# A hybrid decoder layer on eight cores: norm sums and merge sums on VectorE, eight halvings in the top-k search, new orders of all engines

### Which function is being tuned?

```python
D_MODEL, BATCH, SEQ, D_FF = 1024, 8, 2048, 2816
N_HEADS = IDX_HEADS = 8;  HEAD_DIM = IDX_DIM = 64;  TOPK_MAX = 256;  POOL_WINDOWS = (2, 4, 8, 16)

x = x + 0.5 * swiglu(rms_norm(x, ffn1_norm), w1, w3, w2)      # (silu(h @ w1) * (h @ w3)) @ w2

z = rms_norm(x, mix_norm) @ w_in
q, k, v, qi, ki, wi, u, g_attn, g_pool = split(z)
q, k = rope(rms_norm(q)), rope(rms_norm(k));  qi, ki = rope(qi), rope(ki)
# for each block of 128 queries:
score = sum_h wi[h] * relu(qi[h] . ki) * idx_scale            # causal
sel = top_k(score, 256)
y_attn = softmax(q . k[sel] * scale) @ v[sel]
y_pool = (trailing means of u over 2, 4, 8, 16 tokens, minus u) @ pool_w, scaled
merged = sigmoid(g_attn) * (y_attn @ proj_attn) + sigmoid(g_pool) * (y_pool @ proj_pool)
x = x + merged @ w_out

x = x + 0.5 * swiglu(rms_norm(x, ffn2_norm), w1, w3, w2)
```

### What was edited?

Three kinds of Pool instruction move to VectorE, 109 in all: the sums of squares of FFN blocks 1 to 7 (49), those of the mixing norms (28) and the sum of the two halves of the merge (32). `NIT` goes from 10 to 8: with `COUNT_ON_ACT` that takes one count from VectorE (the ninth) and one from ScalarE (the tenth) in each of the 14 tiles that are searched. `SILU` has 7 zeros in place of 71. All orders and the banks are new. Taken along the order of ScalarE, Silu and Exp alternate 28 times before and 46 times after.

```diff
-NIT = 10
+NIT = 8
...
-SILU = {n: s == "1" for n, s in enumerate("11001111100001111000011111111110011101110011110000011111111111111100011111111111011111111100000000001110110000011101111111111111111111001110000000000000000011000011110000010110")}
+SILU = {n: s == "1" for n, s in enumerate("11011111111111111111111111111111111111111111111111111111111111111100011111111111111111111111101111111011111111111111111111111111101111111111111111111111111111111111111111111111")}
 ORDER = {
     "pe": (
-        "ddeeeeeeeeeeeeeeeeeeeeeeeeeeeeeeeeeeeeeeeeeeeeeeeeeeeeeeeeeeeeeeeeeeeeeeeeeeeeeleeeeeeeeeeeeeeeeeeeeeeeeeeeddeeeeeeeeeeeeeeeeeeeeeeeeeeeeeeeeeeegegeee"
+        "ddeeeeeeeeeeeeeeeeeeeeeeeeeeeeeeeeeeeeeeeeeeeeeeeeeeeeeeeeeeeeeeeeeeeeeeeeeeeeeeeeeeeeeeeeeeeeeeeeeleeeeeedeeeeeeeeeeeedeeeeeeeeeeeeeeeeeeeeeeeeeggeee"
...
         def summed(fb, n):
 
-            return (g_fa, 7 * fb - 7 + n) if fb else (v_fa, n)
+            return v_fa, 7 * fb + n
...
@@ vector engine
-                elif kind == "fs" and step[1] == 0 and step[2]:
-                    j = step[2]
-                    e.wait_ge(a_fsq, j + 1)
+                elif kind == "fs" and step[2]:
+                    fb, j = step[1:]
+                    e.wait_ge(a_fsq, 8 * fb + j + 1)
                     if j >= 2:
-                        e.wait_ge(v_fa, j - 1)
+                        e.wait_ge(*summed(fb, j - 1))
                     e.tensor_tensor(out=nacc, in0=nacc, in1=nsq[j % 2], op=ALU.add).then_inc(v_fa, 1)
...
+                elif kind == "ms" and step[2]:
+                    ch, j = step[1:]
+                    e.wait_ge(a_msq, 8 * ch + j + 1)
+                    if j >= 2:
+                        e.wait_ge(v_ma, 7 * ch + j - 1)
+                    e.tensor_tensor(out=macc, in0=macc, in1=msq[j % 2], op=ALU.add).then_inc(v_ma, 1)
...
+                elif kind == "mg":
+                    m = step[1]
+                    if m % 8 == 0:
+                        if m < 24:
+                            e.wait_ge(p_qT, m // 2 + 8)
+                            e.wait_ge(p_qiT, indexed(m // 2 + 7))
+                        else:
+                            e.wait_ge(p_yp, 16)
+                    e.wait_ge(v_m2, m + 1)
+                    e.wait_ge(v_m1, m + 1)
+                    e.tensor_tensor(out=mg[:, m % 8, :], in0=half_a(m), in1=half_p(m), op=ALU.add).then_inc(v_mg, 1)
...
@@ gpsimd
-                elif kind == "fs" and step[1] and step[2]:
...
-                    e.tensor_tensor(out=nacc, in0=nacc, in1=nsq[j % 2], op=ALU.add).then_inc(g_fa, 1)
...
-                elif kind == "ms" and step[2]:
...
-                    e.tensor_tensor(out=macc, in0=macc, in1=msq[j % 2], op=ALU.add).then_inc(g_ma, 1)
...
-                elif kind == "pp" or kind == "pa":
...
-                    e.tensor_tensor(out=mg[:, m % 8, :], in0=half_a(m), in1=half_p(m), op=ALU.add).then_inc(g_mg, 1)
```

More of the change, by code:

```diff
@@ L126, in ffn_norm @@
                 need = [("wo", c, j)] if k else [("xl", c)]
-                yield need + ([("fs", fb, j - 2)] if j >= 2 else []), ("fs", fb, j), [("act", 0.62)] + ([("pool", 1.35) if fb else ("dve", 0.72)] if j else []), None
+                yield need + ([("fs", fb, j - 2)] if j >= 2 else []), ("fs", fb, j), [("act", 0.62)] + ([("dve", 0.72)] if j else []), None
             yield [("fs", fb, 7)], ("fr", fb), [("pe", 1.0), ("dve", 0.3), ("pool", 1.1)], (1, 1)
@@ L143, in mix_in @@
                 need = [("d", BLOCK_OF[0, c], j, 5)] + ([("p2", 4 * c - 1), ("i2", 4 * c - 1), ("q3", 4 * c - 1)] if c else [])
-                yield need + ([("ms", c, j - 2)] if j >= 2 else []), ("ms", c, j), [("act", 0.62)] + ([("pool", 1.3)] if j else []), None
+                yield need + ([("ms", c, j - 2)] if j >= 2 else []), ("ms", c, j), [("act", 0.62)] + ([("dve", 0.72)] if j else []), None
             yield [("ms", c, 7)], ("mr", c), [("pe", 1.0), ("dve", 0.3), ("pool", 1.1)], (1, 1)
@@ L274, in merge @@
                     first += [("ga", m), ("lm", LOAD_AT[31 + d // 4, 3])]
-                last = [("pool", 1.4)]
+                last = [("dve", 0.72)]
                 yield first + ([("pp", m)] if c > 1 else []), ("pa", m), [("pe", 4 * MM), ("dve", 0.72)] + (last if c > 1 else []), (1, 1)
@@ L312 @@
 ORDER = {
     "pe": (
-        "ddeeeeeeeeeeeeeeeeeeeeeeeeeeeeeeeeeeeeeeeeeeeeeeeeeeeeeeeeeeeeeeeeeeeeeeeeeeeeeleeeeeeeeeeeeeeeeeeeeeeeeeeeddeeeeeeeeeeeeeeeeeeeeeeeeeeeeeeeeeeegegeee"
-        "eeeggeggeeeeeeeeeeggeeeaggjjjdeeeegejeeedeeajjahjeeeeeeekeeleeeeeaaeeeejeeeeeheeheeeeeaeaekeeeeeeekelheeeeeeaehbekeeeeeebbeeeeeeeeeeeebbeeeeeekeeheeee"
-        "lhebekhebeeeeeeeekeeebkeeheeeeeeehekeekgeegeeeeeeeeggggeeeeeeeeeeggeeeeeggaejjjejjeeeeggjeejeeaejaejeejgeejegjeeeeeaeejaeeeejeejeeejejeeeeeaaeeljgejee"
@@ L317 @@
[L317 to L324, removed]
@@ L325 @@
-        "ekeekhheeeekekhheeeekkcccciiiicciiiiiiiiiiiiddeeeeeeeeeeeeeeeeeeeeeeeeeeeeeeeeeeeeeeeeeeeeeeeeeeeeeeeeeeeeeeeeeeeeeeeeeeeeeeeeeeeeeeeeeeeeeeeeeeeeeeee"
+        "ddeeeeeeeeeeeeeeeeeeeeeeeeeeeeeeeeeeeeeeeeeeeeeeeeeeeeeeeeeeeeeeeeeeeeeeeeeeeeeeeeeeeeeeeeeeeeeeeeeleeeeeedeeeeeeeeeeeedeeeeeeeeeeeeeeeeeeeeeeeeeggeee"
+        "eeeeggggeeeeeeeeeeeeggaggjejjejeeeedeeeegeeajajheeeeeleeeedjeeeeeaeajhkeeeeeeeeeeheeeeeeeaaeeeekkeeeleheheeeekeeaebeeeeebbheeeeekeeeeeebeebeeeeeeeeebe"
+        "eeebekeleeeheeheebeeeeeekeekhheeeeeekekgeegeeeeeeeggggeeeeeeeeeggeeeeggjjjaeeeejegeeejjgeeejjaaeejeeegjeejgeejeeeajjaeeejeeeeejeeeeeeejeeeaejjaeelgeee"
@@ new lines @@
+        "eeeeeeejeaiijhiiiiihiiiikjheiiijkikihjiejhkieelhiekjiiieieijiieihieiiiijjeeieijjiikhkiihiekhjkihebeeklkehheebeeeeebeekeeehdebekhbeekhedeeekhbbkeeeheee"
+        "eekelebkeheeheeekeekheeeehekhegkehgeeeekheeggggekeheekkeeeeggeaeeegeegejeejeeejeggjaeejajejgeegjejdeeeeejjedeejejeejgeejaajjeeeeeeeejjeeeeejjeeeeeejaa"
+        "eeejjeeeeejeeeeeejaiiiileiliieiejjeiiiiejhjieijeieieihjiijiijeiikihikhjiikhjeeijjekekiihjeehekehjiejjekekhelelejkeehjeeeeejheeekekjheeheeekhjekeheeeee"
+        "ekhjiekeheeekehekeeeiheeeeeeeeekeeleeelkhiieeeiheeeeeeeieekeehiekeeehieeeeekekeeeeeehibeekhheeekebheeebekheeekheeedkheebeeebeeeeeedeeeklekeebeleeeehhb"
@@ new lines @@
+        "eeeeeeekkeehheeeeekkbheeeeeeeeeeeekhheeeeeeeeekekeeehheeeeeeeeeekhkhgkhgekeekeeeggggeeeeeeeeeggaeegejgejjjeeeejejeggaaeejjeeeeeeejgegjaajeeeejjejecjee"
+        "ejejceaajceeecceejjecjceejcecjceccejejecaecjeejejcgjijjiclelijeijjehiehieijeieeejjeeeeejjieeeiieejjeieejieekhjieejeeeeekjhekheejjeikhkehejekjheejekejh"
+        "eekjheejekehjeekjhekejhejekleklejiejheeheeeeeejekekhheeeeejkhjikhikhkijikihhikhijkhikhbkhkhbbkkdllhdhkkhbhbekheeekheeeeeeekeeekhheeeebeeeeebeeeekeeehe"
+        "ekeeeeeeekhheeeeebeeeceeeeceeeeecceekkeheeeecehcececceeeekheeeckhekeekleeeeeeceeelehhececeekkhheeeekeehceeeekeeeekehheeeekekehheeekekhheckeeeekehhecek"
@@ L326 @@
+        "ekehheeeckkchcceekeeeeeecciiiiciiiciiiiiiiiiddeeeeeeeeeeeeeeeeeeeeeeeeeeeeeeeeeeeeeeeeeeeeeeeeeeeeeeeeeeeeeeeeeeeeeeeeeeeeeeeeeeeeeeeeeeeeeeeeeeeeeeee"
         "eeeeeeeeeeeeeeeeeeeeeeeeeeeeeeee"
@@ L328 @@
     "act": (
-        "dddddddddEEEEEEEEEEEEEEgEEEEddEddddddlEEEggdggggggEgEEggggEddddgdgdEEddaggjjjEjjjEgjjdEajjjahjEjjkElffEafaEfjjffEEhhEafafEEkElhEahbfEEfbbfffbfbffhlhbk"
-        "bhbggghgggghgkEgEEggggEEEggEggajjjjEjjjjjjgjjgEjjaEjjajjjjEggfEjjfajjjjaffEjEjjffjjjEffaajjElgEjjfjEEjfaEjijfijjfjjihihfifihjjfjfjiihihjjlhEijjffEiifi"
-        "khijjfiijjjffdjjjfddhdjjhfdjjhhddldbhkfbfbhffbbhhffhhbffbhdlhhkbgggggghhgEghhEgEhgggghEkEdddgdgdddEaEggdjjjjEjgjjjjjgEjajajjjEjjgjjjjjgEjjjjEjjagjjadE"
@@ L332 @@
[L332 to L335, removed]
@@ L336 @@
-        "EEE"
+        "dddddddddEEEEEEEEEEEEEEEEddEEEEddEdgddEdggdgggggEggEgggEgdEEdddggddadgdjjljgjEEjjjEgEajjjajhEEjjlfEjfdEafafjkfEhEfEjhfEaakEElhhEaEbfEfbbfhffbfbfbbklhb"
+        "gghggghgghgkgEEgEgggEEgggEjjjgjjaEjjgjjEjjgjEjajjajjjgEjgjEfjjjEafjajjfjEjfjEjfjEfjEfjaEjjajjElfEfgjEajjifjjifihihfijijfhfijjijhjijhjlhEifjifikjjiEfji"
+        "fhiijjfjjfjddjjdhfdhdjjjhddhdblhhkffbbffbhhbffhdfhbbhlbkhgghggghgghghEhghEgggEghdEdkEgddgdagdgjEdjEjdjjjgEjgajjjjjaEgjjgjEjEjjjjjEjjjjjjEjgajjdajjEfEj"
@@ new lines @@
+        "jfjjEjjjfjjfajajEEjfjEjfEjjfjajiEjiljlfifEjjjifiijfjjijjhfijjfhjiijjjjfijihijhjjhjijjjjihhjjjhjjjijjhljljkhjjfjjhfjjhhfjfhhjfhfhfjjEhhEElEEklhdfEfhEfd"
+        "fEdhhEdfEfEEdEhbdhdhEfhEbdbhEEhhbEbEldEkEElbhhbhhhbhggghggghghghhhgEkEggggEEggagEjjgjjjEjjjgjjjajagjjEjjEjgjjajajjgEjEjEjjjcjjEjjjjjajacjffcEjjjfjjfcj"
+        "jEcjfjjcfjjjjfjcEjjjEajjgjcjijjljjljijEjjjjhhifjijfjEEjjjfjijjjfiEjjEjfjjjiEfjjhjjfjjhhjjjjihhjjhjjjjjjhhjjjjhjjjhjjhjjljkjljjhjfhfjjhhfjfhjjhfhjjfjdd"
+        "hhddhfddhhjbjdhhdkbbllhhdhhbbhhEEfEEhfhEbEEbfhEEfEhhEbcEEffEfEchchcEEEhhkcEEEllEchhchhhhhhhhchhhhhchkcccccccdddddddddEEEEEEEEEEEEEEEEEEEEEE"
@@ L337 @@
     ),
     "dve": (
-        "ddddddddddddddddeeEeEegegggeggeggeggeggEeggEeggEeggEeggegfeeeEeEefEeEeeeedddddddddeeeeeegeggggggggegegegggeegagjdgjjejjjjeajffaehjjjjjjEeEeafkafkeejje"
```

(72 more changed lines are left out.)

### What did one profiled run look like?

One profiled execution on the slowest core, in us unless ns is written; L12 is line 12 of the kernel. 1 busy time (PEld: TensorE's weight loads), 2 busy tenths in 40 slices (PEclk: granted clock), 3 DMA queues, 4 the chain that ended last, 5 costly groups with the idle time before them and its releaser, 6 DMA issues.

```text
span 1633.8 us, 25415 instructions; the slowest of 8 cores (1622.3 to 1633.8 us)
## 1 busy us (share of the span) xinstructions
PE 1488.3 (91%) x7088; PEld 645.1 (39%) x7088; DVE 1073.1 (66%) x1652; ACT 860.5 (53%) x1547; POOL 544.9 (33%) x689
## 2 busy tenths in 40 slices
PE   4988889999999999799999999888997799996999
...
GB/s 123 153 178 187 176 109 134 144 192 115 126 131 134 107 152 135 103 110 148 129 189 152 108 159 164 71 130 109 127 126 147 31 139 130 150 177 108 118 154 153
DMA packets 63062, 221.65 MB, mean 136 GB/s; under 512 B 7120, under 2 KB 7376, under 8 KB 62928
## 3 DMA queue, kind: packets, MB, share of 16 engines
...
## 4 chain that ended last, share of the span: by engine, by line
PE 65%; DVE 11%; issue 8%; ACT 7%; DMA 5%; POOL 3%; DVEq 0%; ACTq 0%; SPq 0%; POOLq 0%
PE pp L638 14%; PE pp L622 13%; PE pp L610 13%; PE pp L784 5%; PE pp L819 3%; DVE sc L1243 3%; PE pp L771 3%; PE pp L806 3%; PE pp L691 3%; DMA fw<-ffn_down 3%; ACT maskb L953 2%; PE pp L759 2%; DMA xs<-x 2%; ACT R L944 2%; PE pp L718 1%
## 5 line engine op out<-in xcount | busy, mean ns | idle before, releaser
L610 PE MATMUL pp<-hT,fw 128*128 128x512 bf16 x1408 | 350.5, 387 | 18.5 <-DVE hT L1089 9.1
L622 PE MATMUL pp<-hT,fw 128*128 128x512 bf16 x1408 | 345.7, 384 | 1.6 <-DVE gT L1105 1.1
L638 PE MATMUL pp<-gT,fw 128*128 128x512 bf16 x1408 | 331.1, 385 | 11.6 <-DMA fw<-ffn_down 9.3
L1404 POOL DMA_DIRECT2D fw<-ffn_up x176 | 97.1, 552 | 439.5 <-PE pp L622 344.3
L1243 DVE SCALAR_TENSOR_TENSOR sc<-R,wsgn,sc 128x512 f32<-128x512 f32 (+3 forms) x266 | 226.4, 870 | 13.9 <-ACT R L944 5.0
L944 ACT ACTIVATE R<-pp,wabs 128x512 f32<-128x512 f32 (+3 forms) x304 | 180.0, 635 | 60.2 <-DVE sc L1243 44.9
L610 PEld LDWEIGHTS pp<-hT,fw 128*128 128x128 bf16 x1408 | 135.1, 99 | 190.7 <-issue 44.1
L638 PEld LDWEIGHTS pp<-gT,fw 128*128 128x128 bf16 x1408 | 133.5, 99 | 188.0 <-issue 43.5
L622 PEld LDWEIGHTS pp<-hT,fw 128*128 128x128 bf16 x1408 | 135.2, 99 | 171.6 <-issue 23.3
L953 ACT ACTIVATE maskb<-sc,sm 128x384 bf16<-128x384 f32 (+13 forms) x98 | 128.3, 1309 | 24.7 <-DVE sm L1288 16.8
L1340 DVE TENSOR_TENSOR E<-E,mT 128x1024 bf16<-128x1024 bf16 x136 | 102.3, 762 | 51.7 <-ACT E L977 51.5
...
## 6 DMA issues: line engine op xcount, KB each, us to landing
fw<-ffn_up POOLq DMA_DIRECT2D x176, 512.0 KB, 6.9
...
```

The lines of the kernel that those rows point to most:

```text
L610: mm = e.matmul(bank(b), lhsT=wv[:, c, :], rhs=hT[:, c, :], start=c == 0, stop=c == 7)
L622: mm = e.matmul(bank(b), lhsT=wv[:, c, :], rhs=hT[:, c, :], start=c == 0, stop=c == 7)
L638: mm = e.matmul(bank(b), lhsT=fslot[i % FW_SLOTS][:, q % 16 * 128:q % 16 * 128 + 128], rhs=gT[:, f, :], start=f == 0, stop=f == 21)
L1404: e.dma_start(out=fslot[i % FW_SLOTS], in_=up_d[k][:, 2048 * j:2048 * j + 2048]).then_inc(d_fw[i % FW_SLOTS], 16)
```

### How fast was the old version?

| | before |
|---|---|
| time, median of 3 runs | 1640.18 us (1635.13 to 1641.73) |
| profiled execution: time, span of its slowest core | 1635.35 us, 1633.8 us |
| spans of the eight cores | 1622.3 to 1633.8 us |
| mean granted TensorE clock | 0.968 to 0.975 |
| TensorE busy | 1488.3 us (91%) |
| VectorE busy | 1073.1 us (66%) |
| ScalarE busy | 860.5 us (53%) |
| Pool busy | 544.9 us (33%) |

### What did the forecast say?

TensorE, busy 91% of the span, was taken as the bound, with only idle time and lowered clock to win back. Gains of 6, 1 and 6 us summed to -13 us, giving 1627 us, range 1606 to 1649.

### Faster or slower?

New time over old: 0.9561, so faster.

| | before | after |
|---|---|---|
| time, median of 4 runs | 1640.95 us (1635.13 to 1641.73, and one of 1803.88) | 1566.61 us (1565.79 to 1569.27) |
| ratio to before | | 0.9561, 95% interval 0.9532 to 0.9590 |
| profiled execution: time, slowest core | 1635.35 us, 1633.8 us | 1567.13 us, 1565.5 us |

The kernel is 4.4% faster, 74 us; 13 us were forecast. Some runs of any kernel here, like the one of 1803.88 us, are slow because the cores of a die are granted a lower clock; the medians take them in and the ratios leave them out, so that kernels are compared by the ratios. Head of the page of core 5, before and then after: span, and busy us of each engine with its share and count.

The account below looks back on a forecast made before the run.

Parts of the forecast that it names:

- Direction: Whole kernel: faster by over 0.5% given 0.60, within 0.5% 0.23, slower by over 0.5% 0.17.
- shorter searches at the last tiles: Searches of the last tiles: each about 4 us shorter, more at the widest tile; 6 us counted on the path.
- the last norm: At the last norm a sum takes 0.69 us on VectorE and not 1.30 on Pool: about 1 us gained.
- fewer waits for VectorE: In the crowded stretches TensorE waits less often for VectorE: some 6 us gained.
- The crowded stretches: Around 700 us and from 1240 to 1320 us, VectorE over 60% busy while TensorE loses time; some 6 us won back.
- VectorE's load: On VectorE: sums +75 us, silu passes -44, counts -21, small passes some -8; load stays about level.
- passes no longer slowed by Pool: Score passes took 1.17 us beside Pool arithmetic, 0.75 without; less Pool work should give VectorE some 10 us back.
- slower rival: Sums queue on crowded VectorE, table loads delay matmuls with v, TensorE's clock falls: 1655 us; slower by over 0.5% 0.17.

### Why was the prediction wrong?

**The cause, outright.** The change made the kernel 74 us faster mostly through the new engine orders, and these pay in full only with the sums off Pool. The new work in the old orders took 1635.0 us, a ratio of 0.9945 to the kernel before: 9 us of gain. The new orders on top of that work bring the ratio to 0.9561, a further 63 us. With the new orders and the sums put back on Pool the kernel took 1597.4 us, ratio 0.9716, which is 25 us slower, so that 25 of the 74 us hang on both; with the sums on Pool and also the tanh tiles of before (hidden tiles whose silu takes one more VectorE pass) 1608.2 us. On the same core TensorE's idle time fell from 145.5 to 93.2 us, and the same matmuls kept it busy 20.5 us less, at a mean granted clock of 0.980 in place of 0.968.

**Direction: right, for a small part of the reason.** The prediction summed 6 us for shorter searches at the last tiles, 1 us at the last norm and 6 us from fewer waits for VectorE: 13 us. What that sum priced is the work, and the work alone brought 9 us in the old orders and about 12 us in two kernels whose orders were made alike (ratios 1.0141 and 1.0067).

**The step that failed: it gave the new orders no term.** The sum priced moved, dropped and shortened work, and the new sequences of all engines, which the diff showed, entered it with nothing and without a reason. The case shows how much hangs on them: the very same work as in the kernel after, in orders placed by a simple model of durations, took 1654.1 us (ratio 1.0067), by the ratios 83 us more than the kernel after. The profile before showed what orders could win: 145.5 us of idle TensorE, of which one wait of 17 us stands at the start and the others are under 5 us, and by an estimate 52 us lost to the reduced clock. The prediction took 13 us out of these 198 us as its likeliest case and 34 us as its best.

**The crowded stretches: mis-sized, and for another reason.** The prediction had 6 us for fewer waits there, from a freer VectorE. Three waits alone (the product with v for the masked E, the transposes for the normed q, the score matmuls for a free bank) went from 31 to 10 us. With the new work in the old orders they stayed at 31 us, so the orders removed them. Over all of TensorE's waits, the new orders took 23 us from those that VectorE ended (82.7 to 59.4 us) and 23 us from those that ScalarE ended (30.1 to 7.1 us).

**VectorE's load: the balance was right, the slowing by Pool too small.** The prediction had the moved and dropped passes cancel on VectorE, and they do: at the lengths that its instructions have with no Pool arithmetic beside them they add up to 1041 us before, 1042 with the new work in the old orders and 1039 in the kernel after. It allowed 10 us for passes no longer slowed by Pool. What the instructions took above those lengths was 98, 64 and 42 us, so that the slowing fell by 34 us with the work and by another 22 with the orders. The score passes show it: of 266, 85 overlapped Pool arithmetic before, 61 with the new work in the old orders, 39 in the kernel after; one takes 0.68 us alone and 1.1 to 1.3 us beside Pool. That this slowing reaches the time was shown by itself: 109 additions on Pool into a tile that nobody reads made the kernel after 45 us slower and VectorE 68 us busier, with no instruction added to VectorE. The waits of TensorE for Pool and for DMAs stayed within 2 us of what they were, and those for VectorE rose from 59 to 88 us.

Beside the extra additions the pass that reads one tile in SBUF and one in PSUM stayed at 0.682 us on average, and at 0.678 us where it overlapped Pool arithmetic; the score pass with two tiles in SBUF went from 0.748 to 0.812 us. The Trainium skill's page "SBUF — State Buffer", section "Who interferes with whom", says that a VectorE instruction with two SBUF inputs contends with a GpSimd one that reads SBUF, and that one with at most one SBUF input, outside its 2-port modes, does not. The trace agrees with that.

**The clock: not a measure of the idle time alone.** The prediction's slower rival had the clock fall when TensorE waits more often. In the trough around the last searches it is lowered (0.86 and 0.83 before, 0.96 and 0.87 after), but with the extra Pool additions TensorE idled 134.8 us, nearly as long as before the change, and its mean clock on the same core was 0.980 and not 0.968. Over the eight cores the mean was 0.973 before, 0.972 with the new work in the old orders and 0.982 in the kernel after, so the higher clock came with the new orders. Why nearly the same idle time costs more clock in one order than in another stays open.

**Eight halvings: small.** About 8 us between ten and eight in orders made alike, with intervals that overlap (ratios 1.0116 and 1.0067); the prediction had 6 us. A return to ten in the kernel after's own orders was not tried.

**Silu against tanh: neither gain nor harm.** With only the old tanh tiles in the new orders the kernel took 1573.8 us, a ratio of 0.9586 against 0.9561. So 38 us more on VectorE and 8 fewer table loads cost together about 4 us, within the intervals. The prediction's rival for a slower end, sums that queue on a crowded VectorE and table loads that stand before the product with v, did not come about: taking the sums off VectorE again cost 25 us, and with 47 table loads in place of 29 on ScalarE the wait of that product fell from 13.8 to 5.2 us.

**What stays open.** Which engine's sequence does it, or which stretch, or how much of it is the banks, was not tested: orders and banks were exchanged only as a whole. The 9 us of the work alone were measured in orders that were not tuned to it, in which ScalarE makes 57 table loads (47 in the kernel after). Fewer overlaps with Pool are one way by which the new orders win, but by an estimate a small one: the extra additions slowed VectorE by 68 us and cost 45 us, and at that rate the 22 us that the orders took off would give some 15 of the 63 us. The rest, in which the shorter waits for ScalarE have as large a share as those for VectorE, was not separated.
